# Attention and expert layer: head 1's choice of experts moved between the first dots, first gathers ahead of the last attention values, x and y by column tiles

## The edit

It has these parts.

- x is loaded by tile, `by_column(x)[t]`, four loads over all 128 partitions with a semaphore each; DVE makes mean and variance of tiles 0 and 1 ahead of its first `sum_chunk`, ACT's sums and squares are left with tiles 2 and 3.
- The first group of the projection waits for each block of `h_t` by itself. The write of na_stage is issued behind that group.
- `CHOOSE_FIRST` keeps head 0 alone (maps 32 to 39). Head 1's steps stand between the first eight dots of head 0.
- The first places are those in slot 3, its last quarter first. Gather 0 waits for head 0's indices and the values of map (2, head 7), gathers 1 to 3 for the last scores, gather 4 for the last values. The power for tile 3's heads is behind gather 7 on POOL, `scale_heads(3)` behind dot 14 on DVE.
- The second chunk of w_query is loaded behind the last scores of a neighbourhood head (map 46), ahead of the ln1 rows.
- All four query groups of tile 0's second chunk and its key scores stand ahead of output group (1, 0) and of the first up; output group (1, 1) follows, one step behind each of ups 0 to 7. The banks of these groups are numbered three further.
- A tile of the output is stored with one store.

```diff
-CHOOSE_FIRST = {32 + i: (i // 8, 2 * (i % 8)) for i in range(16)}
+CHOOSE_FIRST = {32 + i: (0, 2 * i) for i in range(8)}
...
-    g += [("query", (1, b, 0, 1)) for b in range(2)] + [("out", (1, 0))]
+    g += [("query", (1, b, 0, 1)) for b in range(4)] + [("key_scores", (1, 0)), ("out", (1, 0))]
...
-SCHEDULE = [(0, 8, [("query", (1, b, 0, 1)) for b in (2, 3)]), (5, 1, [("key_scores", (1, 0))]),
-            (4, 1, [("out", (1, 1))]), (14, 1, [("mix_t", (2, s)) for s in range(2)]),
+SCHEDULE = [(0, 1, [("out", (1, 1))]), (14, 1, [("mix_t", (2, s)) for s in range(2)]),
...
-        places = [region_v[:, i, :] for i in range(4)]
-        places += [w_flat[T5_SLOT][:, i * D:(i + 1) * D] for i in range(4)]
+        places = [w_flat[T5_SLOT][:, i * D:(i + 1) * D] for i in (3, 0, 1, 2)]
+        places += [region_v[:, i, :] for i in range(4)]
...
-            sp.wait_ge(dve_evac, EVAC[INDEX[("scores", (len(ATT) - 1, maps_of(len(ATT) - 1) - 1))]][1])
+            sp.wait_ge(dve_evac, EVAC[INDEX[("scores", (LAST_NA, 0))]][1])
+            sp.dma_start(w_slot[QUERY_SLOT[1]], w_query[0, :, HALF:D].rearrange("(k p) n -> p k n", p=P))\
+              .then_inc(w_in_slot[QUERY_SLOT[1]], 16)
+            sp.wait_ge(pe_group, INDEX[("scores", (len(ATT) - 1, maps_of(len(ATT) - 1) - 1))] + 1)
...
-                for r in range(GRID_H):
-                    sp.dma_start(out[0, r * GRID_W + t * COLS:r * GRID_W + (t + 1) * COLS, :],
-                                 ln_tmp[r::GRID_H, 1, :]).then_inc(stored, 16)
-            sp.wait_ge(stored, 16 * GRID_H * TILES)
+                sp.dma_start(by_column(out)[t], ln_tmp[:, 1, :]).then_inc(stored, 16)
+            sp.wait_ge(stored, 16 * TILES)
...
-            pool.wait_ge(dve_evac, EVAC[INDEX[("values", (last,))]][1])
-            pool.wait_ge(pe_group, INDEX[("values", (last,))] + 1)
             for n, gather in enumerate(GATHERS):
...
+                if n == 0:
+                    pool.wait_ge(pe_group, INDEX[("values", (ATT.index((2, NA_HEADS - 1)),))] + 1)
+                elif n == 1:
+                    pool.wait_ge(dve_evac, EVAC[INDEX[("scores", (last, maps_of(last) - 1))]][1])
+                elif n == 4:
+                    pool.wait_ge(dve_evac, EVAC[INDEX[("values", (last,))]][1])
+                    pool.wait_ge(pe_group, INDEX[("values", (last,))] + 1)
+                elif n == PLACES:
+                    rsqrt(*heads, 5)
...
-                    if g == FIRST_PROJ:
-                        pe.wait_ge(act_evac, EVAC[INDEX[("h_act", (KB - 1,))]][1])
-                        pe.wait_ge(dve_evac, EVAC[INDEX[("h_dve", (KB - 2,))]][1])
...
+                    if g == FIRST_PROJ:
+                        for k in range(KB):
+                            h_group = ("h_act" if k % 3 == 1 else "h_dve", (k,))
+                            pe.wait_ge(act_evac if k % 3 == 1 else dve_evac, EVAC[INDEX[h_group]][1])
...
-            for r in range(GRID_H):
-                nc.scalar.dma_start(x_sb[r::GRID_H, :, :], x[0, r * GRID_W:(r + 1) * GRID_W, :]
-                                    .rearrange("(t p) d -> p t d", p=COLS)).then_inc(x_in, 16)
+            for t in range(TILES):
+                nc.scalar.dma_start(x_sb[:, t, :], by_column(x)[t]).then_inc(x_in[t], 16)
...
+            for t in range(2):
+                dve.wait_ge(x_in[t], 16)
+                statistics(x_sb[:, t, :])
+                v.bn_aggr(x_mean_var[t], stats[:, :, :]).then_inc(x_agg, 1)
+                dve.wait_ge(x_agg, t + 1)
...
-                    if a == len(ATT) - 1:
-                        scale_heads(t)
-                    elif h == HEAD_ORDER[0] and t > 0:
+                    if h == HEAD_ORDER[0] and t > 0:
                         scale_heads(t - 1)
...
-                    if 0 < head < HEADS - 1 and j < TOPK // 2:
+                    if head < HEADS - 1 and j < TOPK // 2:
                         choose(head + 1, 2 * j)
                         choose(head + 1, 2 * j + 1)
+                    if at == SCALE_AT:
+                        scale_heads(TILES - 1)
```

58 lines of the change are left out of this document (36 added, 22 removed).

## The program it belongs to

```python
h = _layer_norm(x) * (1.0 + sc_a) + sh_a
proj = h @ w_in[l]                       # 6 column chunks of 512
...
mix = jnp.concatenate([o_na, o_diff], axis=-1) @ w_out[l]
x = _layer_norm(DN_ALPHA * x + (1.0 + g_a) * mix, ln1_g[l], ln1_b[l])
h = _layer_norm(x) * (1.0 + sc_f) + sh_f
# experts, per token and head
s_half = jnp.einsum('chpk,pnk->chpn', qc, sub_keys)       # qc = h @ w_query
top_s, top_i = lax.top_k(s_half, 16)
best_s, best_j = lax.top_k(cand_s, 16)                    # 16 x 16 sums
act = jax.nn.gelu(jnp.einsum('chkd,cd->chk', expert_down[expert], xc))
out = jnp.einsum('chk,chkd->cd', g * act, expert_up[expert])
x = _layer_norm(DN_ALPHA * x + (1.0 + g_f) * f, ln2_g[l], ln2_b[l])
```

## Where the time went without the edit

| | |
|---|---|
| median of three runs (lowest, highest) | 1905.46 us (1898.4, 1913.18) |
| profiled execution, its span | 1887.98 us, 1885.7 us |
| PE, DVE, ACT, POOL busy | 80%, 60%, 23%, 52% |
| DMA: gathers (queue q0) | 536.94 MB, 75.6% of 16 engines |
| DMA: SP's loads and stores (q1), ACT's (q10) | 62.19 MB and 3.87 MB |

### Profiler output for the unedited kernel

One profiled execution on the slowest core, in us unless ns is written; L12 is line 12 of the kernel. 1 busy time (PEld: TensorE's weight loads), 2 busy tenths in 40 slices (PEclk: granted clock), 3 DMA queues, 4 the chain that ended last, 5 costly groups with the idle time before them and its releaser, 6 DMA issues.

```text
span 1885.7 us, 14553 instructions
## 1 busy us (share of the span) xinstructions
PE 1503.6 (80%) x4096; PEld 688.1 (36%) x4096; DVE 1138.1 (60%) x2791; ACT 437.2 (23%) x1105; POOL 982.7 (52%) x1049
## 2 busy tenths in 40 slices
PE   5999998878988788867888888876787766777765
PEld 5444457543543343322334333322333222222222
DVE  5532157858566676657666657766656666657743
ACT  3111134423222122122222212221212121112120
POOL 0000000066656566666666666666666666666663
PEclk9999998799999999999999999999999999999998
DMA  9848301189999999999999999999999999999995
GB/s 305 328 167 203 133 23 23 66 305 379 354 330 353 405 347 368 363 367 370 395 358 362 379 361 373 369 377 361 367 373 362 374 364 369 363 378 367 377 368 222
DMA packets 190149, 603.92 MB, mean 320 GB/s; under 512 B 31199, under 2 KB 31607, under 8 KB 189911
## 3 DMA queue, kind: packets, MB, share of 16 engines
q0 software_dynamic: 147456, 536.94, 75.6%
q1 hardware_dynamic: 41207, 62.19, 10.0%
q10 hardware_dynamic: 1408, 3.87, 0.7%
HBM read 599.58 MB, written 3.34 MB: 320 GB/s over the span
## 4 chain that ended last, share of the span: by engine, by line
PE 29%; POOL 22%; DMA 21%; issue 13%; DVE 10%; another core or an unknown queue 4%; ACT 2%; SPq 0%; DVEq 0%; POOLq 0%
PE pair L780 12%; PE pair L579 11%; POOL big L569 11%; POOL region_v L569 10%; DMA big<-in_expert_up,expert_idx 7%; DMA big<-in_expert_down,expert_idx 5%; DMA region_v<-in_expert_up,expert_idx 5%; DMA region_v<-in_expert_down,expert_idx 4%; DVE big L1320 2%; PE pair L611 2%; DVE region_v L1320 2%; PE pair L637 2%; DVE big L1156 1%; DMA big<-in_w_ada 1%
## 5 line engine op out<-in xcount | busy, mean ns | idle before, releaser
L780 PE MATMUL pair<-region_v,big 128*128 128x512 f32 x1024 | 509.5, 622 | 154.9 <-DMA region_v<-in_expert_up,expert_idx 115.3
L780 PE MATMUL pair<-big 128*128 128x512 f32 x1024 | 506.1, 618 | 158.2 <-DMA big<-in_expert_up,expert_idx 122.5
L1320 DVE CUSTOM_DVE_ANT_0 big<-big,pair 128x1024 f32<-128x1024 f32 x256 | 312.2, 1220 | 231.1 <-DMA big<-in_expert_down,expert_idx 202.5
L1320 DVE CUSTOM_DVE_ANT_0 region_v<-region_v,pair 128x1024 f32<-128x1024 f32 x256 | 312.2, 1219 | 191.5 <-DMA region_v<-in_expert_down,expert_idx 156.6
L780 PEld LDWEIGHTS pair<-region_v,big 128*128 128x128 f32 x1024 | 179.9, 194 | 430.2 <-issue 402.8
L780 PEld LDWEIGHTS pair<-big 128*128 128x128 f32 x1024 | 177.7, 191 | 428.0 <-issue 400.4
L569 POOL DMA_INDIRECT big<-in_expert_up,expert_idx x256 | 242.6, 948 | 170.3 <-issue 64.6
L569 POOL DMA_INDIRECT region_v<-in_expert_up,expert_idx x256 | 240.2, 938 | 163.3 <-issue 69.1
L569 POOL DMA_INDIRECT big<-in_expert_down,expert_idx x256 | 247.5, 967 | 87.4 <-issue 70.3
L569 POOL DMA_INDIRECT region_v<-in_expert_down,expert_idx x256 | 242.1, 946 | 89.4 <-issue 71.2
L970 ACT ACTIVATE big<-ident,big 128x128 f32<-128x128 f32 x512 | 168.3, 391 | 328.3 <-DVE big L1277 152.4
(11 more groups left out here) (141 smaller groups left out, 1024.8 us busy)
## 6 DMA issues: line engine op xcount, KB each, us to landing
big<-in_w_ada SPq DMA_DIRECT2D x12, 2048.0 KB, 18.9
big<-in_w_in SPq DMA_DIRECT2D x6, 2048.0 KB, 14.0
big<-in_w_query SPq DMA_DIRECT2D x4, 2048.0 KB, 11.4
big<-in_w_out SPq DMA_DIRECT2D x2, 2048.0 KB, 13.0
region_v<-in_expert_down,expert_idx POOLq DMA_INDIRECT x256
big<-in_expert_down,expert_idx POOLq DMA_INDIRECT x256
region_v<-in_expert_up,expert_idx POOLq DMA_INDIRECT x256
big<-in_expert_up,expert_idx POOLq DMA_INDIRECT x256
```

The costliest lines, as they stand in the source:

```text
L780: last = nc.tensor.matmul(pair[t % 2][:, s * HALF:(s + 1) * HALF], diag[:, j, :], places[place][:, s * HALF:(s + 1) * HALF], start=(h == 0 ...
L1320: v.tensor_tensor_reduce(out=places[place], in0=places[place], in1=u_cur[:, :], scale=1.0, scalar=0.0, op0=ALU.mult, op1=ALU.add, accum_ou ...
```

## Forecast, written ahead of the run

DMA's stream of 1024 expert-row gathers bounds the kernel; only its start, holes and tail can gain. Terms -12.3 + 0.4 - 3.0 - 1.4 - 4.2 + 4.7 - 2.5 = -18.3 us from 1905.46 gave 1887 us, range 1882 to 1892, 8-in-10 1873 to 1900.

## Timing with the edit

Run time went down by 0.57%.

The change makes the kernel a little faster: 1893.4 us (1885.03 to 1901.42, 20 executions) against 1903.63 (1898.4 to 1913.18, 20 executions), a ratio of 0.9943 with a 95% interval of 0.9928 to 0.9959. That is 10.9 us (7.8 to 13.7) where 18.3 were forecast. On another chip, beside three variants, the ratio was 0.9951 (0.9935 to 0.9968).

The account below looks back on a forecast made before the run.

Parts of the forecast that it names:

- rival B: Choose steps only change place: PE bounds late maps, attention gives 2 us, dots cost 8; -12, 1893 us; chance 0.17.
- three signs of being wrong: Rate at 8 to 20 us still 260, last three maps still 9 us, or stream's first 40 us below 0.85 DMA share.
- x load (-5.0): At the start, x in four 128-partition loads runs at 358 GB/s beside w_ada, so DVE's first chunk comes 5.0 us earlier.
- Rival C: At the start, x's new pattern, neighbouring partitions 256 KB apart in memory, is itself slow: -9, 1896 us; chance 0.08.
- First projection (-2.3): PE starts the first projection on single blocks of h_t instead of waiting for all: 2.3 us earlier, bounds 1.6 and 3.1.
- Attention without head 1's steps (-5.0): Late attention without head 1's choose steps: 3 us from the maps, 2 from two pairs behind the last scores.
- Start of the stream (+0.4, -3.0, -1.4): Around the last values: DMA starts 0.4 us later relatively, a hole closes (-3.0), gather 0 is paid for earlier (-1.4).
- The dip (-4.2): Early in the stream, 404 to 420 us: query groups ahead of the first up remove DVE's weigh wait for ACT, -4.2 us.
- what it costs (+4.7): Early in the stream: head 0's slower dots make a 2.1 us hole, PE's wait at output group (1, 0)'s bank 2.6.
- Tail (-2.5): At the kernel's end, one store issue instead of several in a row: the end comes 2.5 us earlier, 1.5 to 3.2.

Follow-up runs that it names:

- flat_x: The changed kernel with each x tile's 128 partitions filled from 128 neighbouring rows of x instead of rows 256 KB apart; one execution, 1868.9 us.
- out_later: The changed kernel with output group (1, 1) one step behind each of ups 4 to 11 instead of 0 to 7; ratio to before 0.9928.
- groups_undone: The changed kernel with PE's groups in the old order and old bank numbering, output group (1, 1) behind ups 4 to 11; 1885.13 us, ratio to before 0.9926.
- weigh_later: choose_back with DVE making the first four weights behind dot 7 instead of dot 4; ratio to before 0.9910, on a second run 0.9947.
- choose_back: The changed kernel with head 1's sixteen choose steps back behind the scores of maps 40 to 47; ratio to before 0.9934.
- late_gathers: The changed kernel with all gathers behind the last values again, tile 3's norm staying behind gather 7; ratio to before 0.9972.
- before_again: The kernel before the change, run again unchanged as a control; its profiled execution took 1913.55 us.

## Looking back

### Why the prediction was right in direction, and where its steps failed

The direction was right, 10.9 us lie in the wide range, and at 0.57% the change is within the 1% that was the likeliest of the three outcomes. But they lie outside the forecast's own range of 14 to 23 and next to rival B's 12. B was right about the attention; its other half, dots that hold up more of the stream (8 us instead of 4.7), does not show in the sum (-3.4 for -3.5), and the rest comes from x's load, which B left as it was. So B's figure is met by chance.

The prediction named three signs of being wrong. The rate of 8 to 20 us was 300 GB/s, between the 260 of the sign and the 358 of the sum. The last maps did still take 9 us for three: in after the pairs of L1254 start at 348.81, 358.83 and 365.36, that is 10.0 and 6.5 us against 9.32 and 7.05 before, no shorter together. And the DMA share of the first 40 us behind the last values was 0.82 (372 to 412), below 0.85; before it was 0.84 (374 to 414). By its own steps:

**x load (-5.0): failed.** The step that failed is "the nearest load of the new form is that of the ln1 rows". That load reads one row again and again; x's rows are 256 KB apart. The first chunk of w_ada came 0.46 us earlier in after; over all traces 0.7 (20.61, 21.84, 21.29 and 20.95 with the old start; 20.15, 20.38, 20.39, 20.52, 20.48, 20.30, 20.58 and 21.01 with the new one). Rival C had the mechanism, with its price too high: the chunk came no later than before, only not much earlier. The Trainium skill (SBUF — State Buffer, "Door 1: The DMA port swizzle") would have made all of x's slowness go with the old partition pattern; the trace has 300 GB/s with all partitions in use. The Trainium skill (DMA: Bandwidth & Descriptors, "Latency and other measured facts") has, for copies between tensors in memory, 207 GB/s with rows 512 KB apart, against 214 that it calls full, and clearly less only from 2 MB on. So it would not have rows 256 KB apart slow either; that they are, in a mix with w_ada, is flat_x's finding, and nothing says why. Why the old pattern, whose rows lie side by side, was as slow as the new one was not tried.

**First projection (-2.3): right, as a remainder.** 3.1 us at the first score map less 0.7 for the chunk is 2.4. No run tried this part alone.

**Attention without head 1's steps (-5.0): the size failed.** The late stretch has a median of 38.2 us in the nine traces without these steps and of 40.7 in the five with them: 2.4 us. That is near the lower bound, "PE bound throughout", and the attention half of rival B. The step that failed is "I give 3 us to the maps": from map 48 to the last score map the medians are 32.6 us with the steps and 32.05 without them, 0.5 us. The 2 us for the two pairs behind the last scores were right: from there to the last values 8.06 to 8.25 us in the five traces and 5.7 to 6.6 in the nine, medians 8.24 and 6.35. The rows of after show why: DVE waits for PE at every map while the clock is at its lower level. The hope that PE would get its clock back sooner was not met. The granted clock from 344 to 360 was 0.70 in after and 0.50 before, but 0.51 in out_later, which has the same code up to there. So the clock varied between executions, and no run shows that the change moved it.

**Start of the stream (+0.4, -3.0, -1.4): right,** 4.4 us at gather 12 for 4.0.

**The dip (-4.2) and what it costs (+4.7): the sum came out, its parts not.** From the last values to gather 64 before took 98.7 and 102.7, after 96.6 and 98.0: -3.4, forecast -3.5. That they agree is luck, with before's two traces 4 us apart and the parts as follows. The order of the groups, which I had at -4.2 + 2.6, costs about 5.6 us against the old order in the presence of head 1's steps. The step that failed is "its work ahead of the first up grows to 16.6 us", which I priced only at the bank: it makes up 0 come 5.4 us later than the old order does in groups_undone. I also didn't read what stands in ACT's list behind those groups, the gelu that DVE waits for; by weigh_later that wait alone costs little, since up 0 is late in any case. The wait at the bank itself came, 3.81 us for 2.6. Head 1's steps between the dots cost 3.1 to 4.5 us, that wait included, where 4.7 were forecast for both. The 5.6 rest on one trace of groups_undone. These two, +5.6 and +3.8, and -7.4 for the early gathers do not add up to -3.4: each was measured with the others in place, and they share the same holes.

**Tail (-2.5): right,** 6.74 - 4.31 = 2.43.

Together: -3.1 - 2.4 - 3.4 - 2.4 = -11.3 us, measured -10.9. The two agree better than the terms are known: the start alone is 3.1 in the traces and 0 or 6.4 in the times. The missing 7 us of the forecast are x's load (4.3) and the attention (2.6). The move of head 1's choice itself gives some 2.4 us in the attention and takes 3.1 to 4.5 back between the dots; against choose_back and weigh_later its net is nothing that the times can tell.

### What to carry over

A work item moved out of a stage saves its own length only where its engine bounds the stage (1.9 us behind the last scores, 0.5 between the maps); read which engine the waits name while the clock is low, and take that bound as the forecast. When groups are put ahead of a first consumer, that consumer comes later by their whole length (up 0 by 5.4 us). Look also at what stands behind them in the list that evacuates them (the gelu, 7.44 us in choose_back), and then ask which of the two chains ends last: only that one costs. And when one wait is closed, look for the next chain that the faster engine runs into (out_later gave its 4.1 us back within 40 us) before pricing the gain.

### What was not expected of the hardware

With x loaded in 4 KB rows that lie 256 KB apart in memory, the rate beside a weight stream was 279 to 300 GB/s (8 to 20 us, eight traces), with rows side by side 373 (one trace), with the same partitions. Two executions of one kernel differed by 5.9 us in the same 144 to 150 us of attention, with PE's granted clock at 0.85 and 0.89; two of before differed by 7 GB/s (370 against 363) over 1000 us of gathers. So a single trace can be some 16 us off the median of its kernel, as before's was (1887.98 against 1903.63).

ACT shows single stalls of 4 to 11 us in the first 70 us of the stream, with a releaser that the profile doesn't know: 7.98 us in out_later, 6.82 in late_gathers (PE's 6.97 hang on it), and 11.26 us up to 403.75 in before's own trace, the evacuation on which the earlier trace rows hangs. Only 3.3 of the last lie behind the end of PE's group (398.51 + 1.95), and 1.9 of the 11.00 in before_again, so most of it is an ordinary wait for PE. The prediction took all of it for a consequence of the order of groups, and it did come again with that order. The page's list of DMA queues has loads of instructions among them, and one such packet lies within 1.6 us of the start of each of the first two stalls (at 433.87 and 382.62). Before's stall has none (the nearest are at 376.01 and 418.20). Whether an engine waited for its code there was not tried.
